# Square sums in column groups, chunks one ahead on VectorE, low halves of pieces 2 to 17 and the late modulation rows at fixed places on VectorE

### What is the reference?

```python
mod = silu(c) @ w_ada + b_ada                     # 6 x 1024: shift1, scale1, gate1, shift2, scale2, gate2
h = rmsnorm(x, norm1_w) * (1 + scale1) + shift1
p = h @ w_in                                       # all branches' inputs from one projection
o_na = neighborhood_attention(na_q, na_k, na_v, rpb)
o_gla = bidirectional gated linear attention (decays from a low-rank product and a log-sigmoid)
o_hg  = the same form for HGRN2 (decays lb + (1 - lb) * sigmoid(f)), 4 heads
merged = g_na * (o_na @ w_na) + g_gla * (o_gla @ w_gla) + g_hg * (o_hg @ w_hgrn)
x = x + gate1 * (merged @ w_out)
h = rmsnorm(x, norm2_w) * (1 + scale2) + shift2
x = x + gate2 * ((silu(h @ w_gate) * (h @ w_up)) @ w_down)
return rmsnorm(x, final_norm_w)
```

### What does the change do?

- The sums of squares: chunk k goes to column group k mod 4 (32 output partitions) instead of all 128; ScalarE copies the partial sums in two halves, TensorE adds them with the matrix of ones, ScalarE takes the square root, VectorE the reciprocal. The matmuls that zero the banks come ahead of the squares, and the two first modulation sums come ahead of the two turns.
- The chunk loop: VectorE scales chunk k + 1 before it waits for ScalarE's rounding of chunk k.
- The low halves of pieces 2 to 17 are made on VectorE, most of them at a written place inside the key and level routines. GpSimd keeps only its level differences and its part of pieces from 18 on.
- The stream has another order: modulation blocks 8 to 14 ahead of piece 3, 15 to 19 between pieces 6 and 11, 20 to 23 between pieces 15 and 20, each used at a written place of VectorE's program (`ADA_OUT` tells the planner when).
- Pieces 7 and 9 are loaded, rounded and lowered at half width.
- The turned gate rows (gt) are made, stored and read back later.

The core of the diff:

```diff
-STREAM += [("w", 2)] + [("ada", e) for e in range(11, 14)] + [("w", 3), ("ada", 14), ("ada", 15)]
-for _e in range(16, NADA):
-    STREAM += [("ada", _e), ("w", _e - 12)]
-STREAM += [("w", n) for n in range(NADA - 12, NP)]
+STREAM += [("w", 2)] + [("ada", e) for e in range(11, 15)] + [("w", n) for n in (3, 4, 5, 6)] + [("ada", 15), ("w", 7)]
+STREAM += [("ada", 16), ("ada", 17), ("w", 8), ("w", 9), ("ada", 18), ("w", 10), ("ada", 19)] + [("w", n) for n in range(11, 16)]
+STREAM += [("ada", 20), ("w", 16), ("ada", 21), ("w", 17), ("ada", 22), ("w", 18), ("w", 19), ("ada", 23)]
+STREAM += [("w", n) for n in range(20, NP)]
...
+
+ADA_OUT = {8: 1.1, 9: 1.2, 10: 1.3, 11: 1.4, 12: 1.5, 13: 1.6, 14: 1.7, 15: 6.9, 16: 7.2, 17: 7.3, 18: 8.9, 19: 9.9,
+           20: 15.1, 21: 16.1, 22: 16.8, 23: 17.5}
...
-    _from = max(_from, _at)
+    _from = max(_from, int(_at))
...
-        _ahead = 1 if _e[1] in (2, 3) else 2 if _e[1] < P_HQ[0] else 4 if _e[1] in P_OUT else 3
+        _ahead = {7: 2, 12: 2, 13: 3, 14: 3, 19: 2, 20: 2}.get(_e[1], 1) if _e[1] <= P_G[0] else 4 if _e[1] in P_OUT else 3
+    elif _e[1] < NADA1:
+        _free.append((_e[1] / NADA1, _k))
     else:
-        _from += _e[1] >= 16
-        ADA_AT[_e[1]] = _from
-        _free.append((_from, _k))
+        assert _from <= ADA_OUT[_e[1]]
+        _free.append((ADA_OUT[_e[1]], _k))
...
+def width_of(p):
+
+    return NLR * KD if p == P_LR else P * KD if PIECES[p]["kind"] == "gk" else COLS
 
 
 def low_split(p):
 
-    if p < 2:
+    if p in (P_LR, P_UP[0]):
+        return 0
+    if p < P_NQ[0]:
         return COLS
-    if p < P_NQ[0] or p == P_UP[0]:
...
-GT_AT = P_HQ[0]
+GT_AT = NA_AT
...
-MIDWAY = P_HGV[1:] + P_F[0:1] + [P_GV0, P_GV1]
+MIDWAY = P_HGV[1:] + P_F[0:1] + [P_GV0, P_GV1, P_NV[1]]
...
-        ADA_BANK = [PM, PG]
+        ADA_BANK = [PG, PM]
...
-                if e == ("w", P_NV[1]):
+                if e == ("w", P_GATE[2]):
...
-                if e == ("w", P_G[3]):
+                if e == ("w", P_GATE[5]):
...
             on_dve = engine is nc.vector
-            c = (0, n) if on_dve else (n, COLS)
+            c = (0, min(n, width_of(p))) if on_dve else (n, COLS)
...
             pe.wait_ge(ck_ld, 16)
+            pe.wait_ge(zero_ready, 1)
+            for to in BANK + [PV]:
+                pe.matmul(to[:, :], ONES, ZERO[:, :], start=True, stop=False)
             for k in range(KD):
+                g = slice(NLR * (k % 4), NLR * (k % 4) + NLR)
                 pe.wait_ge(sq_ready, k + 1)
                 for h in range(2):
-                    last = pe.matmul(PG[:, h * HALF:(h + 1) * HALF], ONES, SQ[k % 2][:, h * HALF:(h + 1) * HALF],
-                                     start=(k == 0), stop=(k == KD - 1))
+                    last = pe.matmul(PG[g, h * HALF:(h + 1) * HALF], ONES[:, 0:NLR], SQ[k % 2][:, h * HALF:(h + 1) * HALF],
+                                     start=(k < 4), stop=(k >= 4))
                 last.then_inc(sq_used, 1)
+            for h in range(2):
+                pe.wait_ge(sq_ready, KD + h + 1)
+                pe.matmul(PM[:, h * HALF:(h + 1) * HALF], ONES, RSTD[:, h * HALF:(h + 1) * HALF], start=True, stop=True
+                          ).then_inc(sq_used, 1)
             pe.wait_ge(c_ready, 1)
-            for to in BANK + [PV]:
-                pe.matmul(to[:, :], ONES, ZERO[:, :], start=True, stop=False)
-            for n in range(2):
-                modulation_sums(n)
-                modulation_columns(n)
+            modulation_sums(0)
+            modulation_sums(1)
+            modulation_columns(0)
+            modulation_columns(1)
...
             act.wait_ge(cb_ld, 16)
-            act.wait_ge(param_in, 2)
+            act.wait_ge(param_in, 3)
             own(act, F(LB[:, 0, :], LB[:, 0, :], ACT.Exp), param_out)
             high_part(0)
+            own(act, F(SM[:, 46:47], EP[:, 1:2], ACT.Sqrt), csig)
...
-            act.wait_ge(param_in, 1)
-            step(F(RSTD[:, :], PG[:, :], ACT.Ln, bias=EP[:, 0:1], scale=1.0 / D))
+            for h in range(2):
+                c = slice(h * HALF, (h + 1) * HALF)
+                F(RSTD[:, c], PG[:, c], ACT.Copy).then_inc(sq_ready, 1)
             act.sem_inc(pg_free, 1)
-            own(act, F(RSTD[:, :], RSTD[:, :], ACT.Exp, scale=-0.5), rstd1)
+            for h in range(2):
+                c = slice(h * HALF, (h + 1) * HALF)
+                act.wait_ge(sq_used, KD + h + 1)
+                F(RSTD[:, c], PM[:, c], ACT.Sqrt, bias=EP[:, 0:1], scale=1.0 / (NLR * D)).then_inc(rstd1, 1)
...
+                if p in (P_GV0, P_GV1):
+                    high_part(high)
+                    high += 1
...
-            dve.wait_ge(rstd1, 1)
-            for k in range(KD):
+            for h in range(2):
+                c = slice(h * HALF, (h + 1) * HALF)
+                dve.wait_ge(rstd1, h + 1)
+                step(dve.reciprocal(RSTD[:, c], RSTD[:, c]))
+
+            def scaled_chunk(k):
+
+                if k not in ADA_PE:
+                    ada_rows(k)
                 modulation(k)
                 own(dve, stt(XT[:, k, :], XT[:, k, :], SCL[:, 0, k:k + 1], RSTD[:, :], ALU.mult, ALU.mult), xs_ready)
-                if k + 1 < KD and k + 1 not in ADA_PE:
-                    ada_rows(k + 1)
+
+            scaled_chunk(0)
+            for k in range(KD):
+                if k + 1 < KD:
+                    scaled_chunk(k + 1)
                 dve.wait_ge(h_hi, k + 1)
                 own(dve, stt(HS[:, KD + k, :], XT[:, k, :], MOD[:, k:k + 1], HS[:, k, :].bitcast(F32), ALU.add, ALU.subtract), h_lo)
             low_part(dve, 1)
...
                 step(ts(K0[:, h, :], KA[:, OWNC], omA, None, ALU.mult))
                 step(ts(PXO[:, 0, h, 1:], FA[:, OWNC], omA, lbA, ALU.mult, ALU.add))
                 step(ts(FA[:, VARC], FA[:, VARC], omA, lbA, ALU.mult, ALU.add))
+                low_part(dve, P_F[h + 1] if h < 3 else P_GK0)
                 dve.wait_ge(f_ready, 3 * h + 2)
                 step(ts(K1[:, h, :], KB[:, OWNC], omB, None, ALU.mult))
...
                 own(dve, stt(XABS[:, :], FB[:, :], -1.0, FB[:, :], ALU.mult, ALU.max), x_abs)
+                low_part(dve, P_HQ[0] if pair else P_GK1)
                 dve.wait_ge(x_ln, pair + 1)
...
+                low_part(dve, P_NK[0])
                 dve.wait_ge(ss_ready, 6)
...
                 level_products(0)
+                low_part(dve, P_NK[1])
                 dve.wait_ge(pg_done, PG_AT["base"])
...
                     level_select(l - 1)
                     if l + 1 < NL:
                         level_diff(dve, l + 1, 1)
+                    if l in (2, 4):
+                        low_part(dve, P_NV[l // 2 - 1])
+                    if l in (1, 3, 5):
+                        ada_rows(20 + l // 2)
                 level_select(NL - 1)
...
-            low = 2
+            low = P_NQ[0]
             for p in range(NP):
-                for e in range(NADA1, NADA):
-                    if ADA_AT[e] == p != P_GV0:
+                if p == P_HGV[1]:
+                    for e in range(8, 14):
                         ada_rows(e)
+                    low_part(dve, P_F[0])
+                    ada_rows(14)
+                if p == P_GK0:
+                    low_part(dve, P_GV0)
+                    ada_rows(16)
+                    ada_rows(17)
+                if p == P_GK1:
+                    low_part(dve, P_GV1)
+                    ada_rows(19)
+                if p == P_NV[1]:
+                    ada_rows(23)
                 while low < NP and LOW_AT[low] <= p and (low <= p + low_ahead(p) or p not in CRITICAL):
                     if low_split(low):
...
                     hgrn_logs()
+                    ada_rows(15)
                 if p == P_GV0:
                     gla_keys(0)
+                    ada_rows(18)
                 if p == P_GV1:
                     gla_keys(1)
-                for e in range(NADA1, NADA):
-                    if ADA_AT[e] == p == P_GV0:
-                        ada_rows(e)
+                    low_part(dve, P_HQ[1])
+                    low_part(dve, P_GQ)
```

More of the change, by code:

```diff
@@ L114 @@
 _last, _loads = {}, [0] * RAWS
-SPLIT_AT, ADA_AT = [], {}
+SPLIT_AT = []
 _free, _from = [(-1, k) for k in range(RING)], 0
@@ L158 @@
            + [f"s{h}" for h in range(8)] + ["dn"])
-PM_USES = ([f"kd{c}" for c in range(6)] + ["gt", "qt", "oa", "nq"] + [f"pt{h}" for h in range(8)] + ["ot0", "ot1", "mt0", "mt1"]
+PM_USES = ([f"kd{c}" for c in range(6)] + ["qt", "oa", "nq", "gt"] + [f"pt{h}" for h in range(8)] + ["ot0", "ot1", "mt0", "mt1"]
            + [f"xt{i}" for i in range(4)] + [f"ut{i}" for i in range(KF)])
@@ L506, in _ @@
                     sp.dma_start(XO[:, :], xo).then_inc(late_ld, 16)
-                width = NLR * KD if e == ("w", P_LR) else COLS
+                width = width_of(e[1]) if e[0] == "w" else COLS
                 src = stream[s, :, 0:width]
@@ L847, in _ @@
                             turn(f"kd{c}", [KB[:, n * P:(n + 1) * P] for n in OTHER])
```

(12 more changed lines are left out.)

17 lines of the change are left out of this document (8 added, 9 removed).

### Where does the old version spend its time?

One profiled execution on the slowest core, in us unless ns is written; L12 is line 12 of the kernel. 1 busy time (PEld: TensorE's weight loads), 2 busy tenths in 40 slices (PEclk: granted clock), 3 DMA queues, 4 the chain that ended last, 5 costly groups with the idle time before them and its releaser, 6 DMA issues.

```text
span 681.5 us, 9814 instructions; the slowest of 8 cores (667.6 to 681.5 us)
## 1 busy us (share of the span) xinstructions
PE 571.9 (84%) x3858; PEld 501.9 (74%) x3858; DVE 422.2 (62%) x625; ACT 332.4 (49%) x426; POOL 158.4 (23%) x55
## 2 busy tenths in 40 slices
...
GB/s 259 278 189 221 181 144 124 123 187 122 70 120 74 108 195 1 174 73 1 147 110 63 63 46 18 247 343 329 270 263 285 241 192 271 333 332 334 336 86 32
DMA packets 21942, 118.98 MB, mean 175 GB/s; under 512 B 2168, under 2 KB 6664, under 8 KB 8840
## 3 DMA queue, kind: packets, MB, share of 16 engines
...
## 4 chain that ended last, share of the span: by engine, by line
PE 51%; DVE 23%; DMA 11%; ACT 9%; issue 6%; SPq 1%; DVEq 0%; ACTq 0%
PE BANK L575 30%; DMA RAW<-in_stream 9%; DVE RAW L1244 5%; PE PG L677 4%; PE PM L688 3%; ACT HI L903 3%; PE PG L806 2%; DVE KB L1307 2%; DVE LO L525 2%; PE PG L701 2%; PE BANK L601 2%; DVE PX L1292 2%; DMA XT<-in_xt 2%; DVE XT L1277 2%; PE PG L722 2%
## 5 line engine op out<-in xcount | busy, mean ns | idle before, releaser
L525 POOL TENSOR_TENSOR LO<-RAW,HI 128x768 fp32r<-128x768 f32 (+2 forms) x44 | 147.8, 3369 | 375.2 <-ACT HI L903 374.9
L903 ACT ACTIVATE HI<-RAW 128x2048 fp32r<-128x2048 f32 (+1 forms) x79 | 149.7, 1898 | 103.4 <-DMA RAW<-in_stream 82.8
L575 PE MATMUL BANK<-HI,HS 128*128 128x256 f32 x880 | 164.6, 289 | 3.1 <-ACTq L970 1.6
L525 DVE TENSOR_TENSOR LO<-RAW,HI 128x2048 fp32r<-128x2048 f32 (+2 forms) x62 | 131.6, 2133 | 20.2 <-ACT HI L903 13.0
L575 PEld LDWEIGHTS BANK<-HI,HS 128*128 128x128 f32 x880 | 138.9, 194 | 5.5 <-issue 4.6
L575 PE MATMUL BANK<-HS,HI 128*128 128x512 f32 (+1 forms) x384 | 115.6, 379 | 15.4 <-POOL LO L525 15.4
L575 PE MATMUL BANK<-LO,HS 128*128 128x256 f32 x440 | 125.3, 285 | 0.0
L575 PEld LDWEIGHTS BANK<-HS,HI 128*128 128x128 f32 x384 | 73.5, 198 | 26.9 <-POOL LO L525 15.8
L575 PEld LDWEIGHTS BANK<-LO,HS 128*128 128x128 f32 x440 | 85.2, 194 | 0.0
L1244 DVE CUSTOM_DVE_ANT_0 RAW<-RAW,CB 128x1024 f32<-128x1024 f32 x36 | 51.3, 1425 | 46.6 <-DMA RAW<-in_stream 45.6
L575 PE MATMUL BANK<-HS,LO 128*128 128x512 f32 (+1 forms) x192 | 72.2, 376 | 0.0
...
## 6 DMA issues: line engine op xcount, KB each, us to landing
...
XT<-in_xt SPq DMA_DIRECT2D x4, 1024.0 KB, 14.9
...
```

Source lines behind the costliest of these rows:

```text
L525: ins = engine.tensor_tensor(part(LO, k, *c), part(RAW, k, *c), high_cols(p, *c).bitcast(F32), ALU.subtract)
L575: last = pe.matmul(to, l, r, start=(k == 0 and m == 0), stop=(k == n - 1 and m == 2))
L903: F(high_cols(p, 0, width), part(RAW, k, 0, width), ACT.Copy).then_inc(hi_done, 1)
```

### What were the times without the change?

| | |
|---|---|
| median of 3 runs | 683.75 us (682.06 to 684.63) |
| profiled execution | 683.3 us, span of its slowest core (core 2) 681.5 us |
| spans of the eight cores | 667.6 to 681.5 us |
| TensorE busy | 571.9 us, 84% of the span |
| VectorE busy | 422.2 us, 62% |
| ScalarE busy | 332.4 us, 49% |
| GpSimd busy | 158.4 us, 23% |
| bytes moved | 118.98 MB, mean 175 GB/s |
| chain that ended last | TensorE 51%, VectorE 23%, transfers 11%, ScalarE 9%, issue 6% |

### What happened to the run time?

New time over old: 0.9236, so faster.

| | before | changed |
|---|---|---|
| median of the runs (range) | 682.9 us of 4 (680.08 to 684.63) | 638.27 us of 4 (629.84 to 648.5) |
| ratio, 95% interval | | 0.9236 [0.9177, 0.9295]: faster |
| profiled execution, its span | 683.3, 681.5 us | 629.84, 628.1 us |
| cores' spans | 667.6 to 681.5 us | 618.6 to 628.1 us |

A second set of six runs gave 0.9249 [0.9195, 0.9304] and 624.6 us.

A forecast was written before the change was run, and what follows sets the result against it. TensorE's waits for GpSimd's low halves and for VectorE, held by modulation-block transfers, were taken to bound the early part. Terms -1.2 - 4.0 - 39.9 + 2.6 - 13.0 + 1.5 = -54.0 took 683.3 to 629 us, range 618 to 640.

The forecast's parts named there:

- Part 1: Square sums at the start: first scaled chunk at 36.3 us instead of 37.5, -1.2 us.
- Part 2: Chunk loop: scaling one chunk ahead, VectorE no longer waits for ScalarE's rounding, -4.0 us.
- Part 3: Pieces 1 to 5, loop end to low-rank piece: modulation blocks moved out, low halves off GpSimd, -39.9 us.
- Part 4: Low-rank piece to the keys of pair 0: block 17 holds up piece 8 in the sync queue, +2.6 us.
- Part 5: Keys of pair 0 to the first level: TensorE waits and restarts go, -13.0 us.
- Part 6: Levels and the rest: levels gain nothing, ScalarE rounds piece 20 ahead of the queries, +1.5 us.
- rival 1: Transfers take 8.6 us instead of 6 when three slots turn at once: 645 us; chance 0.22.
- rival 4: No gain: VectorE, with 14 low halves, becomes the bound of pieces 2 to 10: 682 us; chance 0.03.
- Rival 3: At the start, column groups do not overlap chunks, sums end at 31.4 us as before: 633 us; chance 0.04.
- Rival 2: The queue is ahead, pieces 2 and 8 arrive in time: 611 to 617 us; chance 0.14.
- Rival 5: Slower: late blocks 15 to 23 hold the queue ahead of weights: 747 us if all exposed; chance 0.05.

The follow-up runs named there:

- the experiment: Changed kernel with the chunk loop as in the kernel before (VectorE waits for ScalarE's rounding before it subtracts); ratio 0.9424, loop 36.8 us against 33.7.
- the engine moved alone: Kernel before with only the low halves of pieces 2 to 5 and 7 to 13 moved to VectorE; ratio 1.007, 689.5 against 684.6 us.
- The queue's edit: Changed kernel with block 17 requested behind pieces 8 and 9, blocks 17 to 19 used one place later; no ratio, core spans 615.2 us against 624.3.

### Why was the prediction right, and where it was not?

Predicted -54.0 us and 629; measured -53.4 in the spans of core 2, 629.84 us in the profiled execution, and 638.3 as the median of the four runs, near the upper end of the range. Step by step on core 2:

- **Part 1 has the wrong sign: -1.2 predicted, +2.0 measured** (+1.1 as the median of cores). Three terms of its sum missed. The squares of the last pair ended at 27.75 us instead of 25.2: ScalarE waited for TensorE's round trips and not for x, it began at 15.0 behind the square root's table load, and TensorE's first pair of chunks took 4.22 us, at a granted clock of 0.61. A chunk's passes cost 1.43 us and not 0.44: one chunk lies in one column group, and the rate of 0.11 from the earlier trace rows was of four groups with all data there. The sums so ended at 29.7 instead of 27.0, and the first reciprocal started at 32.3 instead of 29.7. And a reciprocal took 3.35 us, not 3.0.
- **Part 2: -4.0 predicted, -2.9 measured**, and the experiment gives it back as 3.1. VectorE waits three times for TensorE's columns, 1.4 to 1.8 us each, where one wait of 1.6 was counted.
- **Part 3: -39.9 predicted, -42.8 measured.** Mechanism and order of size hold. The stall ahead of piece 2 was 2.4 instead of 4.1 us with no slow restart behind it, the periods were 19.4 as said. The reason given for it, blocks out of the way and the queue, is what the runs show: from the chunk loop to the keys of piece 5 it is 154.8 us before, 111.4 in the changed kernel, 112.6 with GpSimd's low halves kept, and 168.7 with the engine moved alone. Only one count was off: five of twelve blocks left the stretch (24 instructions of two to a block in the earlier trace rows; seven remain), not six of thirteen.
- **Part 4: +2.6 predicted, +5.1 measured.** Block 15, piece 8 behind it, and blocks 16 and 17 came as forecast (195.1, and 213.5 or L+35.3 against L+35.6). Not seen was that piece 9 stands in the same line. It is requested at 210.6 behind block 16, and ScalarE, which waits 7.43 us for it ahead of its evacuations, starts toward the logarithms only at 220.0, though their input was there at some 216. The queue's edit, in which this wait and TensorE's are gone, shows the cause, and takes back more than the part had cost.
- **Part 5: -13.0 predicted, -14.3 measured**, waits gone as said. The stage to the keys of pair 1 gave 5.7 us where 3.3 were counted, by a cause that the prediction counted in part 4 alone, with 3.8 us: in the kernel before, the key products of pair 1 lost 4.3 us beside GpSimd's low half (6.27 - 1.93). Moving the engine alone takes this stage from 46.1 to 40.8 us, and in the variant with GpSimd's low halves the same products lose 8.6 (10.53 - 1.93).
- **Part 6: +1.5 predicted; +1.4 in the levels** for the reason given (ScalarE rounds piece 20 at 384.4, ahead of the queries), and -1.8 behind them, which is no more than cores differ by there (237.3 to 241.5).

The misses of parts 1, 2 and 4 (+3.2, +1.1, +2.5) and the gains of 3, 5 and 6 (-2.9, -1.3, -1.9) nearly cancel; that the sum met 629 so closely is partly luck. Two small slips stand in the sums: L+29.7 adds up to 29.4, and 54 over 13.1 is 4.1 pieces, not 4.2.

Of the rivals, 1 and 4 did not come. Rival 3 had its condition met, as the groups overlap no chunks: the sums ended at 29.7 us, not as late as its 31.4, and the first scaled chunk came another 9.7 behind them. Rival 2 (611 to 617) would have needed the queue's edit, with which cores span 615.2 us. Rival 5 named a real hazard with the wrong price; beside piece 8, which the sum had, one of its pieces, the ninth, was exposed.

What stays open: whether what logarithm and exponential alone lost again behind the loop is more than the scatter of that stage, which the low half ahead of block 13 has since removed, why the last stages gained 1.1 us as the median of cores, how the gain of the new order divides between the sync queue and the blocks' places in VectorE's program, and what the later gate rows are worth, which no run took back.

### What carries over to other kernels?

Where one in-order queue feeds slots that another engine must first empty, the order of requests and the place of the emptying in that engine's program are one decision: moving eleven low halves to the faster engine without it cost 5 us, with it the same move gained 7 on top of the 45 that the rest of the change had brought. List each request with what it waits for and what stands behind it, down to the second piece in the line. And take a rate from a row only where the overlap that made it will be there again.

### What did the runs show of the chip that had not been expected?

- A reciprocal of 128x512 on VectorE takes 3.35 us, 6.5 ns a column. The Trainium skill (VectorE: DVE Perf Modes, "First, the fixed hardware budget") gives a repeat count of eight, from which the prediction estimated 4.3 us; the slope of two short ones gave 3.0. The measurement lies between.
- Passes of 512 float32 columns take 0.36 us in a 32-column group while chunks come singly, and little more over 128 columns (3.44 us for two chunks against 3.11, waits included).
- A one-column addition on VectorE lasted 4.44 us and seven key products 10.53 instead of 1.93 beside GpSimd's subtractions, one of which itself took 5.42 instead of 4.50.
